# Pacing the recurrence by retention steps, and the order of a first block

## The chip, the cores and the metric

The kernel runs on the 8 cores of one Trainium2 chip. Each core runs the same program on its own data: half a prompt sequence and 16 of the 128 sampled sequences. The metric is the device time of the slowest core in microseconds (us). TensorE has two clock levels, 1.2 and 2.4 GHz; a granted clock of 1.00 is the higher one.

## The reference, cut to what matters

One layer of a hybrid decoder, then a final norm. Two groups of heads read the same projection of the normalised input: an S5 group (a linear recurrence of 64 complex states for each of 64 channel groups) and a retention group (8 heads of 128, in chunks of 128 tokens).

```python
proj = rms_norm(x, norm_mix) @ w_in
u, q, k, v, g = split(proj)                       # 1024 columns each
xs = associative_scan(lam_bar, B u);  y = Re(C xs) + D u
s5_out = gelu(y) * sigmoid(gelu(y) @ w_glu + b_glu)
# retention, for each chunk of 128 tokens
scores = (q k^T) * mask;  o = scores v + (q r) * q_decay
r = r * chunk_decay + (k * k_decay)^T v
ret_out = silu(g) * group_norm(o)
x = x + concat(s5_out, ret_out) @ w_out
x = x + swiglu_ffn(rms_norm(x));  y = rms_norm(x)
```

## The kernel before, in words

A core has 17 tiles of 128 tokens. Tiles 0 to 7 are the prefix (the first half of the prompt, whose outputs are not wanted, only its states), tiles 8 to 15 are the core's own prompt tokens, tile 16 holds the sampled tokens. Tiles 8 to 16 are the own tiles. Three blocks of the program follow each other, each with one instruction list for each engine, and a block begins when all engines have ended the one before.

The first block makes the transposed, normalised input hT and the S5 input u. In its step t ScalarE squares tile t (`norm_act_head`, L365, with the root at L367), VectorE scales it into hb (`norm_dve_scale`, L344 to L351), TensorE transposes it (`turn`, L465) and projects u of an earlier group of three tiles (`project`, L478, three, three and two chains of 16 products). ScalarE evicts both (`turned_out` L529, `u_out` L539). Between these, VectorE makes for each of 8 channel tiles the operators of the S5 recurrence (`state_in_op` and `state_out_op`, L657 to L689) in alternate steps; TensorE transposes one (L498, Wop) and multiplies the other (L508, Kop) at the end of the following step, and ScalarE evicts them at the start of the step after that (L549, L560). SP stores all to DRAM and at the end waits for every store. GpSimd loads the weights of u and makes the D diagonals (L443 to L450).

The second block is the retention loop with the S5 recurrence inside it. It goes four times (two heads each) through the 17 tiles: 68 steps n, tile t = n mod 17. Each step projects k and v of its tile (`kv_proj`, L934, 16 products of 512 columns), an own tile also q and gate (`qg_proj`, L945). The own tile of the step before (p) is transposed (L1061, waits for the rotated q from VectorE), scored (L1070) and masked (sT, L1422); that of two steps before (o) is normalised, scaled (ro, L1230) and transposed back (L1080). VectorE's order in a step is: q rotation of p, statistics and yb of o, sT of p, k rotation of n.

The S5 recurrence runs over 8 channel tiles ct, eight phases each. Phase numbers are 8 ct + r. `recurrence(n)` on TensorE has work where r is even (r = 0 and 2 `state_in`; r = 4 and 6 `y_out` of the channel tile before; r = 6 also the sampled states), on ScalarE where r is odd (evictions; GELU at r = 5 and 7), on VectorE in every phase (turns, scans, Xb). Before the change the phase number is the step number, and the phase stands near the end of each engine's step. SP loads hT four tiles ahead and the operators of the next channel tile (`operators`, `outputs`, `turns`, `states`) at fixed steps. The tables mask_t, kdec_t, qdec_t, rowm_t and gnw_t are loaded at the start of this block, and GpSimd zeroes qm and fills mhalf there.

After the 68 steps comes the GLU. The third block holds the output projection and the FFN.

## Time and profile before

| | us |
|---|---|
| median of 3 runs (2229.74 to 2231.12) | 2230.89 |
| the profiled execution's own time | 2227.82 |
| its span, slowest core (core 3) | 2226.3 |
| spans of the eight cores | 2214.3 to 2226.3 |
| TensorE busy | 1932.3 (87%) |
| VectorE busy | 897.5 (40%) |
| ScalarE busy | 478.6 (21%) |
| GpSimd busy | 277.5 (12%) |

A row of the timeline gives the start in us, the length in us, the engine, the line of the kernel, the operation, output and input with their shapes, and how many instructions were merged; in brackets stands the idle time of the engine before it and what ended it. PE is TensorE, PEld its weight load, DVE VectorE, ACT ScalarE, POOL GpSimd, SPq the DMA issues of SP. Line numbers are those of the kernel before. A row of busy times by stretch gives start and end, the length, then the busy time and the number of instructions of PE, PEld, DVE, ACT and POOL, then the granted clock of TensorE, the busy share of the DMA engines and GB/s.

### The profile page before, as it was taken

Reading aid. Unit: us, or ns where it says so; the run is one execution under the profiler, and the core shown is the slowest. Engines: PE = TensorE matmul, PEld = TensorE weight load, DVE = VectorE, ACT = ScalarE, POOL = GpSimd, SP = SyncE. Lnnn points to the kernel's source line nnn. Section 1 sums busy time; section 2 is a strip of 40 time slices with the busy share of each in tenths; the row PEclk is TensorE's granted clock in tenths of the full one; section 3 lists DMA queues with packets and bytes.
Section 4 is the critical chain, followed back from the end, with each engine's and each line's share of the span. In section 5 each row is a group of like instructions: output and inputs, shape, how many; then the busy total and the mean of one; then the engine's idle time right before and its main releaser. Section 6 shows DMA issues by size and latency. Waiting matters only on the chain.

```text
span 2226.3 us, 34663 instructions; the slowest of 8 cores (2214.3 to 2226.3 us)
## 1 busy us (share of the span) xinstructions
PE 1932.3 (87%) x12584; PEld 1062.0 (48%) x12584; DVE 897.5 (40%) x1821; ACT 478.6 (21%) x1085; POOL 277.5 (12%) x292
## 2 busy tenths in 40 slices
PE   0555574898988988979999999999999999999997
PEld 0333352444445444434455466456556546645653
DVE  7444462667666665643152410311221141132027
ACT  3333331242341441432041000000000000000014
POOL 5000001122121121121101011011001101100100
PEclk9877786998998998989999999999999999999999
DMA  9544469726846654508846497186538709636804
GB/s 193 155 140 134 140 159 227 179 97 144 217 105 188 142 142 147 157 22 193 193 45 95 55 117 76 20 114 63 51 53 100 71 6 129 61 38 91 80 1 170
DMA packets 316629, 251.02 MB, mean 113 GB/s; under 512 B 204592, under 2 KB 276144, under 8 KB 312752
## 3 DMA queue, kind: packets, MB, share of 16 engines
q0 software_dynamic: 242176, 100.67, 38.3%
q1 hardware_dynamic: 74288, 148.14, 20.8%
q8 instruction: 104, 1.70, 0.3%
q14 instruction: 61, 0.50, 0.1%
HBM read 303.28 MB, written 46.17 MB: 157 GB/s over the span
## 4 chain that ended last, share of the span: by engine, by line
PE 52%; DMA 1%; ACT 0%; issue 0%; DVE 0%; DVEq 0%; ACTq 0%; SPq 0%
PE ps L1546 31%; PE ps L1559 15%; PE ps L1523 5%; DMA xn<-xs 1%; PE ps L339 0%; DVE actT L1600 0%; ACT sil L1641 0%; ACT sqs L1648 0%; DVEq L1473 0%; ACT mixT L371 0%; DVE xn L1569 0%; ACT small L1655 0%; DVE small L1614 0%; DVE small L1617 0%; DVEq L1599 0%
## 5 line engine op out<-in xcount | busy, mean ns | idle before, releaser
L1546 PE MATMUL ps<-mixT,wgu 128*128 128x384 bf16 x4224 | 687.7, 326 | 1.5 <-ACT mixT L371 1.3
L1546 PEld LDWEIGHTS ps<-mixT,wgu 128*128 128x128 bf16 x4224 | 413.1, 98 | 275.1 <-issue 1.8
L1559 PE MATMUL ps<-w,actT 128*128 128x512 bf16 x1584 | 342.8, 379 | 9.2 <-DVE actT L1600 9.2
L1600 DVE TENSOR_TENSOR actT<-sil,ps 128x384 bf16<-128x384 f32 x132 | 73.2, 554 | 610.4 <-ACT sil L1641 610.4
L934 PE MATMUL ps<-wkv,hTc 128*128 128x512 bf16 x1088 | 266.2, 402 | 24.5 <-POOL mhalf L864 21.6
L1569 DVE TENSOR_TENSOR xn<-xn,ps 128x512 f32<-128x512 f32 x252 | 171.3, 687 | 261.0 <-PE ps L1559 176.4
L1641 ACT ACTIVATE sil<-ps 128x384 f32<-128x384 f32 x132 | 64.9, 492 | 900.8 <-PE ps L1546 900.8
L1559 PEld LDWEIGHTS ps<-w,actT 128*128 128x128 bf16 x1584 | 154.5, 98 | 196.9 <-issue 11.4
L934 PEld LDWEIGHTS ps<-wkv,hTc 128*128 128x128 bf16 x1088 | 108.0, 103 | 159.1 <-issue 56.1
L1503 POOL DMA_DIRECT2D wgu<-w_f x88 | 100.4, 1147 | 619.6 <-PE ps L1546 556.0
L465 PE MATMUL ps<-ident,hb 128*128 128x128 bf16 x272 | 31.7, 308 | 151.3 <-DVE hb L351 150.0
L478 PE MATMUL ps<-ring,wblk 128*128 128x384 bf16 (+1 forms) x768 | 142.2, 351 | 1.9 <-ACT uring L539 1.9
L945 PE MATMUL ps<-wqg,hTc 128*128 128x512 bf16 x576 | 138.2, 388 | 0.0
L1523 PE MATMUL ps<-wo,mixT 128*128 128x512 bf16 x576 | 128.1, 384 | 4.9 <-PEq L758 4.6
L478 PEld LDWEIGHTS ps<-ring,wblk 128*128 128x128 bf16 x768 | 81.8, 108 | 57.8 <-issue 25.0
L465 PEld LDWEIGHTS ps<-ident,hb 128*128 128x128 bf16 x272 | 27.6, 142 | 154.5 <-issue 154.5
L1523 PEld LDWEIGHTS ps<-wo,mixT 128*128 128x128 bf16 x576 | 56.6, 99 | 73.7 <-issue 9.1
L1208 ACT ACTIVATE kx<-ps,kdec_t 128x128 f32<-128x128 f32 x136 | 43.2, 371 | 183.5 <-PE ps L934 183.5
L945 PEld LDWEIGHTS ps<-wqg,hTc 128*128 128x128 bf16 x576 | 54.2, 99 | 55.7 <-issue 4.7
L1274 DVE TENSOR_TENSOR rA<-kx,cs_t 128x256 f32<-128x256 f32 x68 | 32.0, 471 | 95.5 <-ACT kx L1208 92.3
L974 PE MATMUL ps<-uT,Wop 32*128 32x128 bf16 x1024 | 41.1, 238 | 18.6 <-DMA uT<-uT_d 16.2
L1187 ACT ACTIVATE qkT<-ps 128x512 bf16<-128x512 bf16 x36 | 21.5, 598 | 150.6 <-PE ps L1063 150.6
(209 smaller groups left out, 1646.1 us busy)
## 6 DMA issues: line engine op xcount, KB each, us to landing
wgu<-w_f POOLq DMA_DIRECT2D x88, 512.0 KB, 8.5
hTc<-hT_d SPq DMA_DIRECT2D x68, 512.0 KB, 4.2
w<-w_f POOLq DMA_DIRECT2D x11, 2048.0 KB, 17.0
xa<-xs SPq DMA_DIRECT2D x17, 1024.0 KB, 7.0
xn<-xs SPq DMA_DIRECT2D x3, 3072.0 KB, 34.9
y<-yo SPq DMA_DIRECT2D x18, 512.0 KB, 2.7
hT_d<-ring SPq DMA_DIRECT2D x17, 512.0 KB, 7.8
wkv<-w_in POOLq DMA_DIRECT2D x8, 1024.0 KB, 17.4
```

Of the source, the lines that this page charges most:

```text
L465: ins = pe.transpose(ptb[:, kk * 128:(kk + 1) * 128], hb[t % 2][:, k * 128:(k + 1) * 128], ident[:])
L478: ins = pe.matmul(ps[m % 4][:, 0:nt * 128], wblk[ct][:, k, :], ring[g % 2][:, 0:nt, k, :], start=(k == 0), stop=(k == 15))
L934: ins = pe.matmul(ps[j % 3][:], hTc[n % 4][:, k, :], wkv[hp % 2][:, k, :], start=(k == 0), stop=(k == 15))
L945: ins = pe.matmul(ps[j % 3][:], hTc[n % 4][:, k, :], wqg[:, k, :], start=(k == 0), stop=(k == 15))
L1208: ins = a.activation(out=kx[n % 2][:, x * 128:(x + 1) * 128], in_=bank[:, x * 128:(x + 1) * 128], func=AF.Copy, scale=kdec_t[:, t, h:h + 1])
L1503: g.dma_start(out=wgu[fc % 3][:, :, x, :], in_=w_f1[:, c0:c0 + 128].rearrange("(k p) c -> p k c", p=128)).then_inc(s_wgu[fc % 3], 16)
L1523: ins = pe.matmul(ps[n % 4][:], mixT[:, k, ri * 128:(ri + 1) * 128], wo[hf][:, k, cb * 512:(cb + 1) * 512], start=(k == 0), stop=(k == 15))
L1546: ins = pe.matmul(ps[pb + x][:, 0:cn], wgu[fc % 3][:, k, x, :], h2T[:, k, c0:c0 + cn], start=(k == 0), stop=(k == 15))
L1559: ins = pe.matmul(ps[4 + cb][:], actT[k][:, ri * 128:(ri + 1) * 128], w2[:, k, cb * 512:(cb + 1) * 512], start=(k == 0), stop=(k == G - 1))
L1569: v.tensor_tensor(out=xn[:, ri, c0:c0 + 512], in0=xn[:, ri, c0:c0 + 512], in1=ps[bank][:], op=ALU.add).then_inc(s_out, 1)
L1600: v.tensor_tensor(out=actT[fi][:, c0:c0 + cn], in0=sil[n % 2][:], in1=ps[(n % 2) * 2 + 1][:, 0:cn], op=ALU.mult).then_inc(s_act, 1)
L1641: a.activation(out=sil[n % 2][:], in_=ps[(n % 2) * 2][:, 0:384], func=AF.Silu).then_inc(s_sil, 1)
```

## The change

Four parts.

1. In the first block ScalarE does the norm, `turned_out` and `u_out` of a step ahead of the eviction of Wop or Kop.
2. The tables and the gnw table are loaded, and qm and mhalf filled, in the first block (the tables at step 10 of SP's loop, gnw at step 19, the memsets behind the D diagonals on GpSimd). The buffers of the first block are moved to make room.
3. The waits for the last u stores and for the stores of turn tables and D move from the end of the first block into the second, behind the loads of tiles 0 and 1 and ahead of the first load of operators.
4. A new function `phases(n)` says which phases belong to step n: none or one in the prefix tiles (t odd), one or two in the own tiles (two where t is odd). The last phase of a step stands where it stood; the first of two stands amid the step: on TensorE behind `kv_proj`, on ScalarE behind the eviction of k and v, on VectorE between sT and the k rotation. After 17 steps 17 phases are done, as before. SP's loads of operators, turns and states follow the phases of step n - 3.

```diff
--- before.py
+++ after.py
@@ -283,17 +283,17 @@
...
-        uring = [at(base + 65536 + 6144 * i, "uring%d" % i, [128, 8, 384], BF16) for i in range(2)]
-        Cop2 = at(base + 77824, "Cring", [128, 2, 4, 9, 2, 32], BF16)
-        Bp = at(base + 91136, "Bp", [128, 8, 2, 4, 32], BF16)
-        pr = [at(base + 95232 + 2304 * i, "pr%d" % i, [128, 4, 9, 16]) for i in range(4)]
+        uring = [at(base + 144384 + 6144 * i, "uring%d" % i, [128, 8, 384], BF16) for i in range(2)]
+        Cop2 = at(base + 70656, "Cring", [128, 2, 4, 9, 2, 32], BF16)
+        Bp = at(base + 83968, "Bp", [128, 8, 2, 4, 32], BF16)
+        pr = [at(base + 100352 + 2304 * i, "pr%d" % i, [128, 4, 9, 16]) for i in range(4)]
...
@@ -395,6 +395,12 @@
                         sp.wait_ge(s_dd, 6)
                         sp.dma_start(out=DD_d.rearrange("c p x -> p c x"), in_=DD8[:].rearrange("p c i x -> p c (i x)")
                                      ).then_inc(s_esp, 16)
+                    if t == 10:
+                        for dst, src in ((mask_t, mask), (kdec_t, kdec), (qdec_t, qdec), (rowm_t, rowm)):
+                            sp.dma_start(out=dst[:], in_=src).then_inc(s_tab, 16)
+                    if t == 19:
+                        sp.wait_ge(s_Cop, 8)
+                        sp.dma_start(out=gnw_t[:], in_=gnw).then_inc(s_tab, 16)
                     if t - 3 in W_AT:
                         ct = W_AT.index(t - 3)
                         sp.wait_ge(s_wev, 2 * ct + 2)
@@ -423,10 +429,8 @@
                     sp.wait_ge(s_wsp[i], 64)
                     sp.wait_ge(s_csp[i], 64)
                     sp.wait_ge(s_ksp[i], 64)
-                    sp.wait_ge(s_usp[i], 48)
                 for i in range(6):
                     sp.wait_ge(s_hst[i], 16 * (3 if i < 5 else 2))
-                sp.wait_ge(s_esp, 48)
 
             @block.gpsimd
             def _(g):
@@ -448,7 +452,10 @@
                     if i < 2:
                         g.wait_ge(s_dd, 2 * i + 2)
                         g.tensor_tensor(out=DDf[:], in0=DDf[:], in1=DD8[:, :, i, :], op=ALU.subtract).then_inc(s_dd, 1)
+                g.memset(qm[:], 0.0).then_inc(g_qm, 1)
+                g.memset(mhalf[:], -0.5).then_inc(g_qm, 1)
                 g.wait_ge(s_dd, 6)
+                g.wait_ge(g_qm, 2)
                 g.wait_ge(n1["hb"], NT)
                 load_kv(g, 0)
 
@@ -540,6 +547,12 @@
                                      func=AF.Copy).then_inc(s_uev, 1)
 
                 for t in range(22):
+                    if t < NT:
+                        a.wait_ge(s_xa[t % 2], 16 * (t // 2 + 1))
+                        norm_act_head(a, t, xa[t % 2][:], hb[t % 2][:], n1)
+                    if 0 < t <= NT:
+                        turned_out(t - 1)
+                    u_out(t - 1)
                     if t - 2 in W_AT:
                         ct = W_AT.index(t - 2)
                         if ct >= 2:
@@ -561,12 +574,6 @@
                                                in_=ps[4 + ct % 2][q * 32:(q + 1) * 32, 0:256].rearrange("p (n c) -> p n c", n=8),
                                                func=AF.Copy)
                         ins.then_inc(s_kev, 1)
-                    if t < NT:
-                        a.wait_ge(s_xa[t % 2], 16 * (t // 2 + 1))
-                        norm_act_head(a, t, xa[t % 2][:], hb[t % 2][:], n1)
-                    if 0 < t <= NT:
-                        turned_out(t - 1)
-                    u_out(t - 1)
 
             @block.vector
             def _(v):
@@ -744,6 +751,18 @@
 
 
 
+        def phases(n, slot=None):
+
+
+            def count(j):
+                t = j % NT
+                return 1 if j >= NTIL else t % 2 if t < 8 else 1 + t % 2
+            if n < 0:
+                return []
+            first = sum(count(j) for j in range(n))
+            ph = list(range(first, first + count(n)))
+            return ph if slot is None else ph[-1:] if slot else ph[:-1]
+
         def s5_out_at(n):
 
             if n == 66:
@@ -782,9 +801,11 @@
                     sp.dma_start(out=cs_t[n % 4][:].rearrange("p h f -> p (h f)"), in_=csd[t]).then_inc(s_hTc[n % 4], 16)
 
                 tile_in(0)
-                for dst, src in ((mask_t, mask), (kdec_t, kdec), (qdec_t, qdec), (rowm_t, rowm), (gnw_t, gnw)):
-                    sp.dma_start(out=dst[:], in_=src).then_inc(s_tab, 16)
                 tile_in(1)
+
+                sp.wait_ge(s_usp[0], 48)
+                sp.wait_ge(s_usp[1], 48)
+                sp.wait_ge(s_esp, 48)
                 operators(0)
                 tile_in(2)
                 turns(0)
@@ -817,28 +838,27 @@
                             sp.dma_start(out=retp_o[2 * hp - 2:2 * hp].rearrange("x d e -> d x e"),
                                          in_=Rf[:].rearrange("p (x e) -> p x e", x=2)).then_inc(s_retp, 16)
 
-                    ct, r = divmod(n - 10, 8)
-                    if r == 0 and 0 <= ct < 7:
-                        sp.wait_ge(s_ss, ct + 1)
-                        if ct:
-                            sp.wait_ge(s_y, 3 * ct)
-                        operators(ct + 1)
-                        if ct:
-                            outputs(ct)
-                    if n == 66:
-                        sp.wait_ge(s_y, 21)
-                        outputs(7)
-                    ct, r = divmod(n - 13, 8)
-                    if r == 0 and 0 <= ct < 8:
-                        sp.wait_ge(s_ds, ct + 1)
-                        if ct < 6:
-                            turns(ct + 2)
-                        sp.dma_start(out=s5s_o[ct], in_=s5i_t[ct % 2][:].rearrange("p r j s -> p (r j s)")
-                                     ).then_inc(s_s5s[ct % 2], 16)
-                    ct, r = divmod(n - 15, 8)
-                    if r == 0 and 0 <= ct < 6:
-                        sp.wait_ge(s_s5s[ct % 2], 16 * (ct // 2 + 1))
-                        states(ct + 2)
+                    for ph in phases(n - 3):
+                        ct, r = divmod(ph - 6, 8)
+                        if r == 0 and 0 <= ct < 8:
+                            sp.wait_ge(s_ss, ct + 1)
+                            if ct:
+                                sp.wait_ge(s_y, 3 * ct)
+                            if ct < 7:
+                                operators(ct + 1)
+                            if ct:
+                                outputs(ct)
+                        ct, r = divmod(ph - 9, 8)
+                        if r == 0 and 0 <= ct < 8:
+                            sp.wait_ge(s_ds, ct + 1)
+                            if ct < 6:
+                                turns(ct + 2)
+                            sp.dma_start(out=s5s_o[ct], in_=s5i_t[ct % 2][:].rearrange("p r j s -> p (r j s)")
+                                         ).then_inc(s_s5s[ct % 2], 16)
+                        ct, r = divmod(ph - 11, 8)
+                        if r == 0 and 0 <= ct < 6:
+                            sp.wait_ge(s_s5s[ct % 2], 16 * (ct // 2 + 1))
+                            states(ct + 2)
                 sp.wait_ge(s_ds, 8)
                 sp.dma_start(out=s5p_o, in_=s5pf).then_inc(s_fino, 16)
                 sp.wait_ge(a_R, 36)
@@ -860,9 +880,6 @@
                                     op=ALU.mult).then_inc(g_vm, 1)
 
                 load_qg(g, 0)
-                g.memset(qm[:], 0.0).then_inc(g_qm, 1)
-                g.memset(mhalf[:], -0.5).then_inc(g_qm, 1)
-                g.wait_ge(g_qm, 2)
                 g.wait_ge(s_tab, 80)
                 for n in range(NTIL + 2):
 
@@ -1045,6 +1062,8 @@
                     p, o = n - 1, n - 2
                     if n < NTIL:
                         kv_proj(n)
+                    for ph in phases(n, 0):
+                        recurrence(ph)
                     if real(p):
                         m = rth(p)
                         last = p % NT == 16
@@ -1092,7 +1111,8 @@
                             ins = pe.matmul(ps[7][:, X], kh[p % 2][:, X], vh[p % 2][:, X], start=(t == 0 and x == 0),
                                             stop=(t == 15), skip_group_check=True)
                         ins.then_inc(p_kv, 1)
-                    recurrence(n)
+                    for ph in phases(n, 1):
+                        recurrence(ph)
                     if real(p):
                         pe.wait_ge(d_sT, m + 1)
                         if m:
@@ -1218,6 +1238,8 @@
                                 a.wait_ge(p_o, rth(n - 2) + 1)
                         a.activation(out=(vS if t == 16 else vh[n % 2])[:], in_=bank[:, 256:512], func=AF.Copy
                                      ).then_inc(a_v, 1)
+                    for ph in phases(n, 0):
+                        recurrence(ph)
                     if real(o):
                         m = rth(o)
                         hp, t = tile(o)
@@ -1248,7 +1270,8 @@
                         if m >= 2:
                             a.wait_ge(d_y, m - 1)
                         a.activation(out=sg[m % 2][:], in_=bank[:, 256:512], func=AF.Silu).then_inc(a_sg, 1)
-                    recurrence(n)
+                    for ph in phases(n, 1):
+                        recurrence(ph)
                 a.wait_ge(s_ds, 8)
                 for n in range(24):
                     cn = FT[n // 8][1]
@@ -1422,6 +1445,8 @@
                         v.tensor_tensor(out=sT[m % 2][:], in0=ps[4][:, 256:512].rearrange("p (x t) -> p x t", x=2),
                                         in1=mask_t[:, int(p % NT == 16), :].unsqueeze(1).broadcast_to([128, 2, 128]),
                                         op=ALU.mult).then_inc(d_sT, 1)
+                    for ph in phases(n, 0):
+                        recurrence(ph)
                     if n < NTIL:
                         hp, t = tile(n)
                         v.wait_ge(a_k, n + 1)
@@ -1434,7 +1459,8 @@
                             if real(n - 2):
                                 v.wait_ge(p_tr, rth(n - 2) + 1)
                         rotary((kS if t == 16 else kh[n % 2])[:], kx[n % 2][:], n, kd)
-                    recurrence(n)
+                    for ph in phases(n, 1):
+                        recurrence(ph)
                     for hp, i in sample_items(n):
                         sample_state(hp, i)
                 for i in range(8):
```

## Rows read from the trace of the kernel before

**Rows 1.** Busy time by stage (stretch, length, then each engine's), TensorE's granted clock, DMA.

```profile
63.09:300.19 237.10, 143.28 (x928) 89.82 (x929) 103.25 (x144) 88.89 (x138) 0.00 (x0) 0.76 0.43 134
...
355.38:379.45 24.07, 14.80 (x99) 7.41 (x99) 1.19 (x3) 2.19 (x4) 0.00 (x0) 0.66 1.11 248
...
379.45:999.60 620.15, 537.32 (x4529) 284.04 (x4526) 399.28 (x1017) 217.52 (x616) 123.67 (x157) 0.93 0.56 143
...
1038.78:2226.30 1187.52, 1164.76 (x6528) 632.74 (x6528) 296.68 (x457) 124.24 (x252) 110.47 (x101) 0.99 0.59 80
```

**Rows 2.** Waits in 63.09 to 300.19: engine, tile, released by: total, times, longest.

```profile
PE ps L465 <- DVE hb L351: 93.4, 13, 7.4
...
ACT Wring L549 <- PE ps L498: 78.9, 7, 13.0
```

**Rows 3.** Timeline of one step of the first block.

```profile
201.32 0.41 PE L508 MATMUL ps<-Cring,Bq 128*32 128x256 bf16 x8
...
201.91 1.54 ACT L560 ACTIVATE Kring<-ps 32x256 bf16<-32x256 f32 x4 [10.92 <-PE ps L508]
...
203.47 1.91 ACT L365 ACTIVATE hb<-xa 128x2048 bf16<-128x2048 f32 x1
...
205.58 0.15 DVE L344 TENSOR_SCALAR small<-small 128x1 f32<-128x1 f32 x1 [9.71 <-ACT hb L365]
...
206.48 2.35 DVE L351 SCALAR_TENSOR_TENSOR hb<-xa,small,gam 128x2048 bf16<-128x2048 f32 x1 [0.18 <-DVE small L347]
...
209.18 1.86 PE L465 MATMUL ps<-ident,hb 128*128 128x128 bf16 x16 [7.45 <-DVE hb L351]
```

**Rows 4.** Timeline: an operator's last instruction, the norms of tiles 4 and 16.

```profile
68.15 0.75 DVE L689 SCALAR_TENSOR_TENSOR Cring<-pr,pr 64x576 bf16<-64x576 f32 x1
...
78.77 0.15 DVE L344 TENSOR_SCALAR small<-small 128x1 f32<-128x1 f32 x1 [9.86 <-ACT hb L365]
...
296.68 0.15 DVE L344 TENSOR_SCALAR small<-small 128x1 f32<-128x1 f32 x1 [10.68 <-ACT hb L365]
```

**Rows 5.** Timeline: one chain of the u projection at full clock.

```profile
310.89 2.77 PE L478 MATMUL ps<-ring,wblk 128*128 128x384 bf16 x16
```

**Rows 6.** Timeline: VectorE and GpSimd beside each other in the first block.

```profile
24.78 2.35 DVE L351 SCALAR_TENSOR_TENSOR hb<-xa,small,gam 128x2048 bf16<-128x2048 f32 x1
...
26.07 3.96 POOL L438 MEMSET Cring<- 128x4608 bf16 x1
...
27.13 6.55 DVE L632 COPY LPr<-cf 128x32 f32<-128x32 f32 x1
```

**Rows 7.** Timeline of the seam between the first and second block.

```profile
340.49 0.57 SPq L420 DMA_DIRECT2D E_d<-E8s  x1
...
348.62 0.33 SPq L781 DMA_DIRECT2D hTc<-hT_d  x1
...
353.90 0.74 SPq L764 DMA_DIRECT2D uT<-uT_d  x1
...
369.43 3.93 PE L974 MATMUL ps<-uT,Wop 32*128 32x128 bf16 x64 [9.12 <-DMA uT<-uT_d]
```

**Rows 8.** Busy time by stretch in the retention loop: prefix, own, prefix.

```profile
504.83:567.38 62.55, 52.95 (x479) 28.63 (x477) 41.69 (x98) 16.18 (x48) 13.47 (x16) 0.86 0.70 167
...
567.38:656.86 89.48, 82.03 (x685) 43.01 (x683) 61.53 (x164) 38.65 (x108) 18.06 (x26) 1.00 0.62 154
...
656.86:725.12 68.26, 54.75 (x477) 30.54 (x478) 43.06 (x98) 15.35 (x45) 13.92 (x15) 0.85 0.71 173
```

**Rows 9.** One own step: its busy times, and its timeline.

```profile
463.96:472.44 8.48, 7.96 (x50) 3.95 (x48) 4.83 (x15) 2.84 (x10) 0.93 (x2) 1.00 0.22 75
...
469.81 0.42 DVE L1422 TENSOR_TENSOR sT<-ps,mask_t 128x256 bf16<-128x256 f32 x1 [2.97 <-PE ps L1070]
...
474.93 0.42 DVE L1274 TENSOR_TENSOR rA<-qx,cs_t 128x256 f32<-128x256 f32 x1
...
476.69 0.27 PE L1061 MATMUL ps<-ident,qh 128*128 128x128 bf16 x2 [0.64 <-DVE qh L1277]
```

14 lines of the change are left out of this document (7 added, 7 removed).

## The prediction, as it went on record before the changed kernel ran

> **What bounds the kernel now.** The first view to read is the table of busy time by stage [rows 1]. The reader sees four stages on one core. From 63 to 300 us, the steady part of the first block, TensorE is busy for 143.3 of 237.1 us and its granted clock is 0.76. From 379 to 1000 us, the retention loop, it is busy for 537.3 of 620.2 us at clock 0.93. From 1039 us on it is busy for 1164.8 of 1187.5 us at 0.99, and no line of that stage is in the change. So the first block is the loosest stage, the seam after it comes next, and the retention loop has 83 us of idle time and some 43 us of low clock (0.07 x 620).
>
> The second view is the waits of the first block [rows 2]: TensorE waits 93.4 us for the normalised tile hb (13 times, once a tile), and ScalarE waits 78.9 us in seven places for the transposes of Wop (the seven evictions of Kop in between are alike). The third view shows one such step in order of time [rows 3]: TensorE ends its step with the Kop product at 201.3, ScalarE evicts it at 201.9 (1.54 us), only then squares the next tile (203.5, 1.91 us), VectorE scales it (206.5, 2.35 us), and TensorE goes on at 209.2 after 7.45 us idle. The two engines take turns, because ScalarE's queue has the eviction of what TensorE made last ahead of the norm of the next tile. VectorE's norm of tile 4 begins at 78.8 and of tile 16 at 296.7 [rows 4]: 217.9 us for 12 steps, 18.16 us each.
>
> **First block, order of ScalarE.** The change puts norm, hT and u evictions ahead of the Wop or Kop eviction. The norm of tile t+1 then stands behind TensorE's step t-1 and not behind step t. I count each engine's work for a step.
> VectorE: 103.3 us busy over 13 steps [rows 1] is 7.9; inside the norm 0.6 more is idle (from 205.58 to 206.48 with 0.3 of work in it, rows 3) and about 0.3 between the operator's dependent steps: 8.8 us.
> TensorE at full clock: 16 products of 384 columns take 2.77 us [rows 5]; steps 3 to 15 have 35 such chains, 97 us, and 13 turns at half of 1.86 us [rows 3] are 12 us, operators 8 us: 117 us, less about 0.1 of overlap for each chain: 8.7 us a step.
> ScalarE: 88.9 us over 13 steps, 6.8 us [rows 1], plus half a microsecond of waiting inside the norm.
> The chain over two steps: end of TensorE's step t-1, eviction 1.9, square 2.1, statistics, root and reciprocal 0.9, scale 2.4, turn, and a step of three chains of 9.1: 17 us with latencies, 8.5 a step. Four limits between 7.3 and 8.8 us lie so close that they will not all be met. TensorE will idle a little after its two-chain steps, and a stretch at half clock costs half its length. I take 9.6 us a step; the ends are 8.8 and 11.5 (TensorE at the old mean clock: 8.7/0.76). 12 steps save 12 x (18.16 - 9.6) = 102.7 us. Ahead of them the norm of tile 4 no longer waits for the first Wop eviction: VectorE finishes its operator at 68.9 and could begin at 69.1 instead of 78.8 [rows 4], another 9.7. **Sum 112 us; ends 90 and 122.** DMA does not undo it by bytes: share 0.43 of 18.2 us is 7.8 us of all engines for one step [rows 1], under 9.6, though at 0.8 busy. The xa load has nearly two steps to land.
>
> The memsets of qm and mhalf move into this block, at about 41.8, behind the D diagonals on GpSimd, where VectorE computes coefficients that every later step follows. The qm memset has 4096 elements; the one of 4608 took 3.96 us [rows 6], so it is 3.5 us. In [rows 6] VectorE's copy into LPr is blocked for 6.55 us while memsets and D products run, but the two-input scale (24.78, 2.35 us, as long as the 2.35 in rows 3) is not longer although the memset starts within it, nor is the memset. The coefficients at 41.8 are two-input products. I take 0; the ends are 0 and 3.5. The Trainium skill, SBUF — State Buffer, section Who interferes with whom, says that a VectorE instruction with two SBUF inputs contends with a GpSimd one that reads SBUF and not with one that only writes it; by that rule the memset costs nothing here, where a plain lock on either engine would add 3.5 us. The mask and decay tables, issued at step 10 of SP, and gnw at 19 take SP's queue about 0.5 us each, and SP is a step ahead of need. The moved buffers only change addresses: 0.
>
> **Seam.** VectorE's turn tables end the block as before (43 us after the norm of tile 16, with no wait on TensorE in it): 0. Their store is issued at 340.5, and the next block's first load follows at 348.6 [rows 7]: 8.1 us, of which all but about a microsecond is the wait for landing. It is now waited for in the next block behind two tile loads. Those loads queue behind 2 MB of store, so the first tile lands at about 351 on the old scale, not at once; TensorE started at 355.4 and starts at 351. Then it stood for uT (9.12 us in rows 7): uT was issued at 353.9 and landed 15.5 us later among the other loads. Now it is issued at about 350, with 0.8 MB of tables gone and the wqg load begun 7 us earlier: it lands at about 365.5. The phase that needs it stands at the end of tile 1, after two projections (11 us: the 24.1 us of tiles 0 and 1 in rows 1 less 9.1 of idle and 3.9 of phase, so at 362). It ends at 369.4, and tile 2 begins there and not at 379.45: **10 us; ends 4 and 16**.
>
> **Retention loop, new pacing.** Before, each step holds one phase. Now the eight prefix tiles have four and the nine own tiles thirteen (by the code 1 and 2 in turn, so three in two tiles), the first of two amid the step.
> Prefix: the two stretches in [rows 8] took 62.6 and 68.3 us (of three alike), mean 65.4; TensorE is busy for 53.0 and 54.8 at clock 0.86 and 0.85. Taking the loss of clock off leaves 44.4 us of work at full clock. Two TensorE phases of some 2.9 us move out: 38.6. What remains idle: ro, qkT and the sample states in the first tiles after the own ones, where no projection covers them, 8 us; low clock 4. So 50.6, 14.8 less, three times 44 us; the first head pair gives 1. VectorE paced prefix tiles: k rotation and a phase are 4.7 us [rows 9] to a projection of 3.6 (the chain of rows 5 by 512/384, less overlap). With half its phases it paces them no more.
> Own tiles (one such stretch: TensorE busy for 82.0 of 89.5 us, rows 8, so little to win): 5.8 us of TensorE phases come in for each of three head pairs and 2.3 in the first, 20 us. Then the stalls. In [rows 9] the step that starts at 463.96 has its score product masked at 469.8, then VectorE turns k (1.3), does one phase (until 474.9, 3.4 us), turns q, and TensorE gets it at 476.7, 0.64 late. With two phases q is 3.4 us later. If TensorE's part of the two is at the end of the step it covers 2.2 to 3.7 of that: 0.9 late. If it is amid the step, it delays the scores as well and covers nothing: 3.9 late. Eight of the sixteen double steps are of each kind: 38 us. Half of it is old lateness no longer paid in the single steps and the clock loses little: I take 14 us net beyond the 20. So 45 - 34 = **11 us faster; ends 45 faster (q's lateness hidden by the projection) and 20 slower (38 paid in full, with low clock behind it)**. The operator loads follow phases one tile later in SP's loop; SP waits there with the tile loads three ahead: 0, or up to 5 once.
>
> **Sum.** 112 + 10 + 11 = 133 us off the profiled execution's own time of 2227.8 (span 2226.3), 2094.8; the median of the runs lies 3.1 above it, so 2098.
>
> **Rivals.**
> (a) The clock holds the first block: idle after two-chain steps keeps it at 0.76. Then 11.5 us a step and 80 + 9.7 = 90 us there, 2120. For it: every idle stretch of 7 us was followed by half clock; against it: the idle left is under 3 us.
> (b) The retention loop gains its 45: 2064. For it: half of the double steps hide the second phase behind a projection; against it: VectorE is then the longer engine in own tiles (two steps of 4.7 of work and 1.3 of waiting for the scores and three phases of 3.4 are 22.2; TensorE has twice 8.5 and one and a half phases of 2.9, 21.3).
> (c) Own tiles lose in full: 20 slower there, 2129.
> (d) The new order does nothing, because the late eviction holds TensorE's banks as long as the early one held the norm: only seam and loop, 2210. Against it: the eviction has a whole TensorE step until its bank is wanted.
> (e) Slower than before: amid the step the phase stalls ScalarE's ro and VectorE's k rotation together, at all sixteen double steps. Without any such stall the change is worth 112 + 10 + 45 - 20 = 147 us, so it decides from 9.2 us for each; at 10 us the time is 13 above 2231, 2244. The largest stall that a q rotation caused is of the order of a phase, 3.4 us.
>
> **How the numbers follow.** Forecast 0.45, (a) 0.22, (b) 0.13, (c) 0.14, (d) 0.03, (e) 0.03. The range takes in (a), (b) and (c) with some of the unknown of the first block: 2060 to 2142. A measurement of this kernel tells 0.2%, 4.5 us, from no change. Faster by over 0.2%: all but (e) and a sliver, 0.95; same 0.02; slower 0.03.
>
> **What would show it.** Turns of tiles in the first block 9 to 10 us apart with the waits for hb under 2 us a step, clock over 0.9; the scale of tile 2 as early as now; the first projection about 3 us after the store of the turn tables would have landed; prefix stretches near 51 us; in own tiles waits for qh of 3 to 4 us every fourth step. The prediction is wrong if the first block keeps over 12 us a step, or if own tiles grow by more than 12 us a head pair.

## The result: 3% faster, and a retention loop that grew where it was to shrink

The changed kernel takes 0.969 of the time before (95% interval 0.9671 to 0.9709). Its undisturbed executions took 2159.9, 2161.8 and 2163.2 us against 2231.0; two others, with the clock of one die down, are left out of every comparison, and that is why the plain median of its runs (2225 us) says nothing. The forecast was 2098 us with a range of 2060 to 2142. The gain is 69 us and not 133, and the time lies 20 us above the range.

Busy times by stretch of the changed kernel, columns as in [rows 1]: steady part of the first block, seam (tiles 0 and 1), retention loop from tile 2 to its end, last stage.

```profile
64.58:181.57 116.99, 113.45 (x929) 74.04 (x929) 103.65 (x145) 87.16 (x137) 0.00 (x0) 1.00 0.90 277
...
234.61:246.28 11.67, 11.24 (x99) 5.45 (x100) 2.37 (x6) 3.08 (x7) 0.00 (x0) 0.84 1.09 242
...
246.28:931.03 684.75, 558.80 (x4527) 289.02 (x4527) 395.47 (x1014) 224.28 (x619) 123.58 (x157) 0.89 0.56 132
...
970.43:2158.30 1187.87, 1164.77 (x6528) 632.76 (x6528) 296.74 (x456) 123.87 (x252) 110.47 (x101) 0.99 0.61 80
```

The last stage is unchanged to 0.4 us. The same 929 instructions of the first block take 117.0 us at clock 1.00 where they took 237.1 at 0.76 [rows 1], and tiles 0 and 1 take 11.7 where they took 24.1. The loop takes 684.8 where it took 620.2: 64.6 us longer. TensorE's idle time in it went from 82.8 to 126.0 us (+43), and what it lost by running at half clock while it was busy from 38.4 to 58.3 us (+20). What is left, the work at full clock, is the same to 2 us: the same products in another order.

**First block.** One step in order of time, then TensorE's and ScalarE's largest waits in it (total, times, longest).

```profile
101.53 1.52 ACT L573 ACTIVATE Kring<-ps 32x256 bf16<-32x256 f32 x4
103.07 1.91 ACT L365 ACTIVATE hb<-xa 128x2048 bf16<-128x2048 f32 x1
...
106.48 0.15 DVE L344 TENSOR_SCALAR small<-small 128x1 f32<-128x1 f32 x1 [0.17 <-DVE Cring L696]
...
107.38 2.35 DVE L351 SCALAR_TENSOR_TENSOR hb<-xa,small,gam 128x2048 bf16<-128x2048 f32 x1 [0.18 <-DVE small L347]
...
110.92 1.06 PE L472 MATMUL ps<-ident,hb 128*128 128x128 bf16 x16
```
```profile
PE ps L472 <- DVE hb L351: 10.2, 5, 6.7
...
ACT small L367 <- DVE small L344: 20.8, 13, 3.0
```

The turns shown (tile 8 into hT) start without idle ahead of them, 1.2 us after hb is ready, and take 1.06 us for 16 where they took 1.86 at half clock [rows 3]. TensorE waits 10.2 us for hb, 6.7 of it once ahead of tile 3, and not 93.4 [rows 2]. What paces the block now is VectorE: its norm begins when its own operator is done (0.17 us idle, released by Cring), and ScalarE waits for VectorE's statistics. It is busy for 103.65 of 117.0 us. TensorE, busy for 113.45 of them, has little room left either.

**Seam.** DMA issues and TensorE's first work; then the first wait inside the loop.

```profile
221.49 0.57 SPq L426 DMA_DIRECT2D E_d<-E8s  x1
223.04 0.51 SPq L800 DMA_DIRECT2D hTc<-hT_d  x1
...
232.71 0.42 SPq L783 DMA_DIRECT2D uT<-uT_d  x1
234.61 8.88 PE L951 MATMUL ps<-wkv,hTc 128*128 128x512 bf16 x32 [23.22 <-DMA cs_t<-csd]
244.00 1.07 PE L991 MATMUL ps<-uT,Wop 32*128 32x128 bf16 x32
...
261.85 5.46 PE L951 MATMUL ps<-wkv,hTc 128*128 128x512 bf16 x16 [7.77 <-DMA cs_t<-csd]
```

The store of the turn tables is issued at 221.5 where it was at 340.5 [rows 7]. The first load follows after 1.6 us and not 8.1. From the store to tile 2 it takes 24.8 us and took 39.0: 14.2 less. TensorE's first phase (twice x32, one of the two shown) stands behind tiles 0 and 1, and no wait for uT is ahead of it, where 9.12 us of waiting stood behind tile 0.

**Retention loop.** Prefix tiles 2 to 7 of the first head pair; then a prefix stretch, an own stretch and the next prefix stretch, which answer [rows 8].

```profile
246.28:284.58 38.30, 27.47 (x174) 12.71 (x173) 8.97 (x21) 5.65 (x19) 0.00 (x0) 0.87 0.94 238
...
393.50:445.75 52.25, 43.30 (x324) 22.26 (x322) 33.86 (x77) 13.44 (x43) 14.53 (x16) 0.93 0.77 165
445.75:563.81 118.06, 99.40 (x844) 51.22 (x839) 69.02 (x183) 44.04 (x115) 17.16 (x25) 0.88 0.54 132
563.81:623.35 59.54, 46.89 (x322) 23.67 (x322) 33.14 (x77) 12.53 (x40) 13.19 (x15) 0.86 0.65 136
```

The prefix stretch fell from 62.6 to 52.3, the next from 68.3 to 59.5; the own stretch between them rose from 89.5 to 118.1, its clock from 1.00 down to 0.88. Summed tile by tile:

| stretch | length before, after | idle | half clock | half clock while busy |
|---|---|---|---|---|
| prefix tiles from tile 2 on | 229.1, 203.2 | 38.9, 39.7 | 30.7, 22.2 | 27.6, 18.1 |
| own tiles | 391.1, 481.6 | 44.0, 86.2 | 13.6, 52.8 | 10.8, 40.2 |

"Half clock", here and below, is the time of the tiles times one minus their granted clock. A part of it falls into waits and so stands under idle too. The last column counts only the time in which TensorE was busy, and only it may be added to the idle time: own tiles went from 44.0 + 10.8 + 336.3 of work at full clock to 86.2 + 40.2 + 355.1. So 19 us of work came in, 42 of idle time and 29 of half clock.

What TensorE waited for in the loop, then the first of these lines for that own stretch alone, then the longest wait of all, in the last head pair:

```profile
PE ps L1080 <- DVE qh L1300: 52.4, 16, 6.0
PE ps L1099 <- ACT ro L1252: 18.8, 10, 3.3
PE ps L991 <- DMA uT<-uT_d: 13.1, 2, 10.3
```
```profile
PE ps L1080 <- DVE qh L1300: 14.7, 4, 5.4
```
```profile
813.10 3.92 PE L991 MATMUL ps<-uT,Wop 32*128 32x128 bf16 x64 [10.30 <-DMA uT<-uT_d]
```

Before, the loop waited 29.5 us for qh, in 21 places of at most 3.2 us, 17.3 for ro and 7.1 for uT. Now it is 52.4 for qh, in 16 places of up to 6.0. In own tiles alone the waits for qh went from 25.8 to 49.0. Those for uT stood in prefix tiles; all 13.1 us now stand in own tiles. The 10.30 us wait belongs to phase 56, the first of a double step. The operators that it needs replace those that phase 54 has used, one step earlier, and this load of uT, issued at 793.6, landed after 19.1 us, where the seven others took 6.7 to 10.8. The 64 products behind the wait run at half clock too.

A double step whose TensorE phase lies amid the step, timeline of TensorE and VectorE:

```profile
313.85 3.61 PE L951 MATMUL ps<-wkv,hTc 128*128 128x512 bf16 x16
317.39 1.07 PE L991 MATMUL ps<-uT,Wop 32*128 32x128 bf16 x32
...
322.02 0.42 DVE L1445 TENSOR_TENSOR sT<-ps,mask_t 128x256 bf16<-128x256 f32 x1 [2.62 <-PE ps L1089]
322.37 1.48 DVE L1313 TENSOR_TENSOR rt<-wzr,E 128x512 f32<-128x512 f32 x2
325.19 0.92 DVE L1297 TENSOR_TENSOR rA<-kx,cs_t 128x256 f32<-128x256 f32 x1 [0.26 <-issue]
326.89 1.48 DVE L1313 TENSOR_TENSOR rt<-wzr,E 128x512 f32<-128x512 f32 x2
331.77 0.43 DVE L1297 TENSOR_TENSOR rA<-qx,cs_t 128x256 f32<-128x256 f32 x1 [0.38 <-DVE s5i_t L1407]
...
333.53 0.37 PE L1080 MATMUL ps<-ident,qh 128*128 128x128 bf16 x2 [5.27 <-DVE qh L1300]
333.91 3.57 PE L962 MATMUL ps<-wqg,hTc 128*128 128x512 bf16 x8
```

VectorE waits 2.62 us for the scores, behind TensorE's phase; then it does a phase (322.4 to 325.2), turns k, does the second phase (326.9 to 331.8) and turns q last. TensorE stands still for 5.27 us, and the products behind the wait run at half clock: eight of 512 columns take 3.57 us, in a chain that takes 3.61 for sixteen at full clock in the first row.

### The profile page after: what moved, and what is told of

Same layout as the page of the kernel before. It is cut to its first block, busy times and chain, and to the rows that moved or that the text cites. A ratio compares the mean times of both kernels' runs of the same rounds, so it can differ in the third digit from the quotient of the medians.

```text
span 2158.3 us, 34671 instructions; the slowest of 8 cores (2151.8 to 2158.3 us)
## 1 busy us (share of the span) xinstructions
PE 1918.5 (89%) x12584; PEld 1048.4 (49%) x12584; DVE 896.4 (42%) x1821; ACT 486.5 (23%) x1091; POOL 277.3 (13%) x292
## 3 DMA queue, kind: packets, MB, share of 16 engines
q1 hardware_dynamic: 74288, 148.14, 22.3%
## 4 chain that ended last, share of the span: by engine, by line
PE 54%; ACT 0%; issue 0%; DVE 0%; DVEq 0%; ACTq 0%
PE ps L1572 32%; PE ps L1585 16%; PE ps L1549 6%; PE ps L339 0%; DVE actT L1626 0%; ACT sil L1667 0%; ACT sqs L1674 0%; DVEq L1499 0%; ACT mixT L371 0%; DVE xn L1595 0%; ACT small L1681 0%; DVE small L1640 0%; DVE small L1643 0%; DVEq L1625 0%; ACTq L1666 0%
## 5 line engine op out<-in xcount | busy, mean ns | idle before, releaser
L1529 POOL DMA_DIRECT2D wgu<-w_f x88 | 100.4, 1147 | 620.2 <-PE ps L1572 556.0
L962 PE MATMUL ps<-wqg,hTc 128*128 128x512 bf16 x576 | 158.4, 428 | 0.0
L485 PE MATMUL ps<-ring,wblk 128*128 128x384 bf16 (+1 forms) x768 | 121.5, 318 | 0.0
L485 PEld LDWEIGHTS ps<-ring,wblk 128*128 128x128 bf16 x768 | 74.7, 98 | 41.7 <-issue 1.1
L962 PEld LDWEIGHTS ps<-wqg,hTc 128*128 128x128 bf16 x576 | 59.7, 109 | 67.6 <-issue 25.7
L472 PE MATMUL ps<-ident,hb 128*128 128x128 bf16 x272 | 21.2, 240 | 62.5 <-DVE hb L351 61.2
L1297 DVE TENSOR_TENSOR rA<-kx,cs_t 128x256 f32<-128x256 f32 x68 | 32.1, 472 | 102.3 <-ACT kx L1228 96.9
L1207 ACT ACTIVATE qkT<-ps 128x512 bf16<-128x512 bf16 x36 | 21.5, 597 | 212.2 <-PE ps L1082 212.2
L1445 DVE TENSOR_TENSOR sT<-ps,mask_t 128x256 bf16<-128x256 f32 x36 | 15.3, 425 | 121.6 <-PE ps L1089 121.6
L901 POOL TENSOR_TENSOR sg<-sg,gnw_t 128x256 f32<-128x256 f32 x36 | 30.5, 848 | 242.3 <-ACT sg L1272 242.3
```

The costliest lines, as they stand in the source:

```text
L485: ins = pe.matmul(ps[m % 4][:, 0:nt * 128], wblk[ct][:, k, :], ring[g % 2][:, 0:nt, k, :], start=(k == 0), stop=(k == 15))
L962: ins = pe.matmul(ps[j % 3][:], hTc[n % 4][:, k, :], wqg[:, k, :], start=(k == 0), stop=(k == 15))
L1297: v.tensor_tensor(out=A, in0=x4, in1=cs, op=ALU.mult)
L1529: g.dma_start(out=wgu[fc % 3][:, :, x, :], in_=w_f1[:, c0:c0 + 128].rearrange("(k p) c -> p k c", p=128)).then_inc(s_wgu[fc % 3], 16)
```

## The experiments

All ratios are to the kernel before on the same chip, with the 95% interval; 0.001 is 2.2 us. "Own" and "prefix" are the sums of the table above for the run. The changed kernel has own 481.6 (idle 86.2, half clock 52.8) and prefix 203.2. The runs were made on several chips, on which the kernel before took 2231 to 2236 us, so a difference of a few us between two traces says little.

**The parts, each alone.** The change in three: the pacing with everything that follows `phases`, ScalarE's order in the first block, and the rest (tables, memsets, store waits, buffers).

First, the change with its pacing taken out:

```diff
             def count(j):
                 t = j % NT
-                return 1 if j >= NTIL else t % 2 if t < 8 else 1 + t % 2
+                return 1
```

> The changed kernel with one phase in every step, as before; order of the first block, seam and tables as changed. From tile 2 to the output projection the changed kernel took 65 us more than the one before, although it began 133 us earlier. Theory (the pacing loses it, by double steps in own tiles): 2162 - 65 = 2097 us, 0.940 of before, and no wait for the q rotation over 3.3 us. Rival (the loop is slower because it starts among other loads or with other tables, whatever the pacing): 2150 to 2162 us.

0.9397 (0.9373 to 0.942), 2097 us. The loop, its two stretches that answer [rows 8], and the wait for qh in the loop:

```profile
251.98:865.80 613.82, 532.09 (x4529) 280.52 (x4526) 398.55 (x1017) 217.01 (x616) 123.95 (x156) 0.94 0.59 145
...
383.80:446.49 62.69, 53.04 (x479) 28.74 (x477) 41.67 (x98) 16.14 (x48) 13.57 (x16) 0.86 0.70 168
446.49:535.95 89.46, 82.03 (x685) 43.02 (x683) 61.49 (x164) 38.55 (x108) 18.11 (x26) 1.00 0.63 153
...
PE ps L1080 <- DVE qh L1300: 28.9, 20, 3.2
```

The own stretch is back at 89.5 us and clock 1.00, the prefix stretch at 62.7. Own is 390.9 (idle 43.9, half clock 12.2), prefix 222.9. Tile 2 begins at 252.0, 5.7 us later than in the changed kernel: TensorE's first phase stands behind tile 0, waits 1.7 us for uT there, and the next projection runs at half clock (6.0 us). The loop is 70.9 us shorter. The pacing as a whole costs 65 us (59 to 72, both intervals taken together); without it the change is 6% faster than before, as the theory had it.

Then the pacing alone on the kernel before:

```diff
+        def phases(n, slot=None):
...
-                    recurrence(n)
+                    for ph in phases(n, 1):
+                        recurrence(ph)
```

> The kernel before with the new pacing alone. Theory (the pacing costs the same whatever stands ahead of it): 65 us slower from tile 2 on, less some 3 at the seam for the later first phase: 2231 + 62 = 2293 us, 1.028. Rival (the pacing is harmful only in company with the earlier start): within 20 us of before.

1.0226 (1.0206 to 1.0246): 50 us slower than before, 12 less than the theory. Own 485.9 (idle 91.9, half clock 51.2), prefix 197.3, and tile 2 begins at 373.9, 5.5 us earlier. The loss in own tiles is there in full without the other parts; it isn't a collision with them. What differs is the prefix: by the traces the pacing gains 31.8 us there on the kernel before, and 19.7 beside the other parts. That is 12 of the 15 us between 50 and 65; the rest is no more than the spread.

The order of ScalarE alone:

```diff
+                    if t < NT:
+                        a.wait_ge(s_xa[t % 2], 16 * (t // 2 + 1))
+                        norm_act_head(a, t, xa[t % 2][:], hb[t % 2][:], n1)
...
                     if t - 2 in W_AT:
```

> The kernel before with ScalarE's new order in the first block alone. In the changed kernel the store of the turn tables came 119 us earlier. Theory (all of that is the order; the later stages do not give any of it back): 2231 - 118 = 2113 us, 0.947. Rival (the memsets and tables moved out of the way share in it, or the loads of the loop now collide): 2120 to 2135 us.

0.9469 (0.9446 to 0.9492): 118 us faster (113 to 124), as the first block had shown and the theory had it.

The rest of the change alone:

```diff
-                    sp.wait_ge(s_usp[i], 48)
...
-                sp.wait_ge(s_esp, 48)
...
+                sp.wait_ge(s_usp[0], 48)
+                sp.wait_ge(s_usp[1], 48)
+                sp.wait_ge(s_esp, 48)
```

> The kernel before with the tables, memsets and store waits moved alone (and the buffers that this needs). In the changed kernel tile 2 began 133 us earlier, 14 more than the store of the turn tables. With one phase a step the phase that needs uT stands in tile 0, which took 6 us of those 14 back in the run with one phase each. Theory: 2231 - 9 = 2222 us, 0.996. Rival (the longer seam only hides other loads): within 3 us of before.

0.9977 (0.9963 to 0.9992): 5 us (2 to 8), between the theory's 9 and the rival's 3. In its trace tile 2 begins at 373.7 and not at 379.45, 5.7 us earlier. So of the 14 us that the seam gained in the changed kernel some 6 belong to these edits, another 5 to the pacing, which puts TensorE's first phase one tile later, and some 3 to both together. The three parts alone give -118, -5 and +50, together -73, against -69 measured, the same within the intervals.

**Which part of the pacing stalls.** In this one TensorE does all its phases at the end of the step, VectorE and ScalarE as in the change:

```diff
                     if n < NTIL:
                         kv_proj(n)
-                    for ph in phases(n, 0):
-                        recurrence(ph)
...
-                    for ph in phases(n, 1):
+                    for ph in phases(n):
                         recurrence(ph)
```

> The changed kernel with TensorE doing both phases of a double step at the end of its step; VectorE and ScalarE keep theirs amid. Theory (TensorE's phase amid the step delays the scores and with them VectorE's second phase and the next q rotation): the eight waits of 3.9 to 6.0 us after double steps whose first phase is TensorE's fall to about 1 us, 38 to 8 us, and the low clock behind them goes (8 x 3.4 us): 2162 - 57 = 2105 us. Rival (VectorE simply has more work than TensorE in own tiles, wherever TensorE's phase stands): waits of 3 us or more stay, 2150 to 2165 us.

0.9501 (0.9477 to 0.9525), 2120 us, 15 above the theory's number and 30 below the rival's. The eight waits behind the double steps of this kind were 38.3 us in the change (3.9 to 6.0 each) and are 12.2 now: six of them shrink to 0 to 1.9, two stay at 3.7 and 4.2. A wait of 4.4 behind a double step of the other kind, which was 4.3 in the changed kernel, stays too. Own 449.0 (idle 65.2, half clock 35.7). The own stretch that was 118.1:

```profile
439.23:544.27 105.04, 92.94 (x842) 49.14 (x838) 69.14 (x183) 44.23 (x115) 17.33 (x25) 0.95 0.60 145
```

TensorE's phase amid the step costs 42 us (35 to 49) of the 65. The rest has to do with two phases in a step at all, and with the wait for uT, which is still 12.7 us in own tiles.

**Fewer double steps.** One phase in each step but none in the first prefix tile and two in the first own tile:

```diff
-                return 1 if j >= NTIL else t % 2 if t < 8 else 1 + t % 2
+                return 1 if j >= NTIL else 0 if t == 0 else 2 if t == 8 else 1
```

> The changed kernel with another pacing: no phase in tile 0 of each head pair, two in tile 8, one in all others. Tile 8 has no q rotation, scores or statistics. Theory (only a double step with the full own work stalls, and tile 0 has stalls of its own that a phase makes longer): 2 to 4 us less than with one phase each for each head pair, 2085 to 2095 us. Rival (any double step costs a stall of 4 us and the low clock behind it): 2097 + 4 x 7 = 2125 us.

0.9476 (0.9433 to 0.9518), 2114 us, above the theory and 11 under the rival. Three of the four double steps are followed by a wait of 3.0 to 4.1 us for qh, and in one TensorE waits 4.3 for uT. Own 409.3 (idle 55.8, half clock 18.9), and prefix 227.7, where one phase in each step has 222.9. Even one moved phase a head pair costs 18 us (7 to 28).

**Is it the clock or the wait?** TensorE is given 32 spare products in each of the eight places, ahead of the wait for q:

```diff
+                        two = phases(p)
+                        if len(two) == 2 and two[0] % 2 == 0:
+                            pe.wait_ge(a_R, m + 1)
+                            for k in range(32):
+                                pe.matmul(ps[7][:, 256:512], ...)
                         pe.wait_ge(d_q, m + 1)
```

> The changed kernel with 32 spare products of 256 columns (3.4 us, into columns of PSUM that nothing reads) on TensorE ahead of the wait for the q rotation, in the eight steps that follow a double step whose first phase is TensorE's. They fit inside waits of 3.9 to 6.0 us. Theory (half clock follows each such wait and costs 3.4 us more for it): clock stays at 1.00 there, 2162 - 8 x 3.4 = 2135 us, with the tiles' own order unchanged. Rival (the clock falls for another reason, or the stall is all the loss): 2158 to 2165 us.

0.9619 (0.9602 to 0.9635), 2146 us, 16 less than the changed kernel (10 to 21) and 11 above the theory. Half clock in own tiles goes from 52.8 to 29.0, 24 us off where the theory wanted 27, but own falls by 11.8 only, to 469.8. The same own stretch and the wait in the loop:

```profile
444.56:555.62 111.06, 98.88 (x891) 55.23 (x900) 68.75 (x183) 44.02 (x115) 17.57 (x25) 0.95 0.57 136
...
PE ps L1086 <- DVE qh L1306: 22.6, 16, 4.3
```

The spare products take 3.65 us in each place, 29 in all, and they fit: with the waits for q that remain in own tiles (18.7) they fill 47.9 us, where those waits were 49.0. While TensorE is busy, half clock costs 21.5 us and not 40.2. Of these 18.7 us own tiles keep 11.8. The rest went into other waits, among them 3.6 us more for uT and 2.1 for ScalarE's copy of the state, for which the spare products are made to wait. So half clock is a part of the loss and not the larger one: own tiles are still 79 us longer than before.

**Better places.** Double steps only where neither of VectorE's phases is one of the long ones (4.8 us to a mean of 3.5), and TensorE's phases at the end:

```diff
-                return 1 if j >= NTIL else t % 2 if t < 8 else 1 + t % 2
+                if j >= NTIL or t < 8:
+                    return 1 if j >= NTIL else t % 2
+                return 2 if t in ((8, 10, 12, 14), (8, 9, 11, 13), (8, 11, 13, 14), (8, 10, 12, 13))[j // NT] else 1
```

> The changed kernel with four phases in the prefix tiles and thirteen in the own ones still, but the double steps chosen: one of them at tile 8 of each head pair, and none that holds one of VectorE's long phases (numbers 9, 25, 33, 41, 49, 57, 65, of 4.8 us where others take 3.4); TensorE does both phases at the end of a step. The waits for q of over 3 us that stayed when only TensorE's phase was moved (3.7, 4.4 and 4.2 us) all followed a double step with a long phase. Theory (those two things make a double step stall): no wait for q over 3 us behind a double step, own tiles 449 - 22 us, 2120 - 22 = 2098 us. Rival (a double step gives VectorE too much whichever phases it holds): 2112 to 2120 us.

0.9647 (0.9632 to 0.9661), about 2152 us: the theory fell, and the time is above its rival's too. Its waits in the loop and after it:

```profile
PE ps L1080 <- DVE qh L1300: 45.1, 20, 4.5
...
PE ps L993 <- DMA uT<-uT_d: 22.1, 3, 15.3
```

The waits that the theory named did nearly go: one of the sixteen double steps is followed by a wait for q of over 3 us (4.5, behind tile 8), the others by 2.9 at most. But the sum behind double steps stayed (21.3 us, against 22.3 with TensorE's phases at the end), and the seven long phases, now in single steps, are followed by 19.2 us, where two of them had 5.7. So a long phase makes q late in a single step too, and the waits for qh are 45.1 us, against 34.1. The waits for uT are 22.1, against 12.7: phases 55 and 56 now share tile 8 of the last head pair, one step behind phase 54, and TensorE waits 15.3 us there for a load that lands 20.5 us after its issue.

**q first.** One phase in each step, and VectorE turns q of the next step before it does the phase:

```diff
                         rotary(qh[m % 2][:], qx[m % 2][:], p, qd)
+                    for ph in phases(n - 1, 1):
+                        recurrence(ph)
```

> The changed kernel with one phase each step, and VectorE's phase moved from the end of its step to behind the q rotation of the next step. Theory (the waits for q are VectorE's order alone: the rotation queues behind a phase): the waits for q, some 27 us in all, fall under 5 us, the statistics come 3.4 us later and give 5 to 10 us back as waits for ro: 2097 - 15 = 2082 us. Rival (VectorE is late with everything, so the wait only changes its name): 2095 to 2110 us.

0.9429 (0.941 to 0.9448), 2104 us, against 0.9397 with the phase where it was: 7 us more (0 to 14), as the rival had it. The waits of TensorE in the loop:

```profile
PE ps L1099 <- ACT ro L1252: 40.1, 23, 5.6
...
PE ps L1080 <- DVE qh L1300: 2.6, 1, 2.6
```

The wait for qh went from 28.9 to 2.6 us, that for ro from 17.2 to 40.1. It changed its name: what VectorE does behind its phase is late, q before, the statistics that ro needs now.

Both together, placed double steps and q first:

> The chosen double steps and TensorE's phases at the end, as in the run before the last, with VectorE's last phase of a step moved behind the q rotation of the next. Theory (the prefix keeps its 20 us and the own tiles lose only what VectorE's total needs): 10 us under the better of the two, 2075 to 2088 us. Rival (in own tiles VectorE, with 13 phases, is the longer engine, and any order pays it): 2095 us or more.

0.9575 (0.9556 to 0.9594), 2136 us, own 460.2 (idle 63.9, half clock 45.8). The time is the rival's: none of the orders tried makes the double steps free.

**Is it VectorE's work?** The change with 12 of VectorE's large instructions left out in each of the eight channel tiles, so its S5 output is not the reference's. Of the two turns two of four products and both sums are gone, of the eight scans four; in the loop VectorE's instructions go from 1014 to 918. (The expectation counts 13.)

```diff
                     if half == 0:
-                        tt(rt1[:], wz[:, 1], es_, ALU.mult)
-                        tt(rt2[:], wz[:, 0], es_, ALU.mult)
                         tt(wz[:, 0], wz[:, 0], ec, ALU.mult)
-                        tt(wz[:, 1], wz[:, 1], ec, ALU.mult)
                     else:
-                        tt(wz[:, 0], wz[:, 0], rt1[:], ALU.add)
-                        tt(wz[:, 1], wz[:, 1], rt2[:], ALU.subtract)
+                        tt(wz[:, 1], wz[:, 1], ec, ALU.mult)
...
-                    for r in range(2):
+                    for r in range(1):
```

> The changed kernel with 13 of VectorE's large instructions for each channel tile left out (three of four products and one of two sums of each turn, and one of the two scans each time), about 9.8 us for a channel tile, 1.2 us a phase, 63 us over the 52 phases of the own tiles. TensorE's and ScalarE's work and all waits are the same. The S5 states are then not the reference's. Theory (with thirteen phases VectorE is the longer engine in own tiles, and its total sets their pace): own tiles fall by 40 to 60 us with the low clock, 2162 - 50 = 2112 us. Rival (the stalls come from where TensorE's phase stands and from latencies between engines, not from VectorE's total): under 20 us less, 2142 us or more.

0.9448 (0.9404 to 0.9492): 54 us (43 to 65, both intervals taken together) less than the changed kernel, as the theory had it, own 439.0 (idle 60.3, half clock 28.7). VectorE's busy time in own tiles fell from 286 to 239 us.

The same instructions left out with one phase in each step:

> The same instructions left out of the changed kernel with one phase in each step. Theory (with one phase a step TensorE is the longer engine nearly everywhere): only the waits for q, 29 us, can go and some low clock, 2097 - 20 = 2077 us, so the leaving out is worth less than half of what it is worth with the new pacing. Rival (VectorE paces both): as much less as with the new pacing, about 2050 us.

0.9293 (0.9224 to 0.9363): 23 us (7 to 39) less than with them, as the theory had it, own 382.8, prefix 210.1. VectorE's busy time in own tiles fell from 253 to 217 us. The waits for qh in the loop, first with the change's pacing, then with one phase each:

```profile
PE ps L1080 <- DVE qh L1300: 30.4, 10, 5.5
```
```profile
PE ps L1080 <- DVE qh L1300: 16.5, 7, 3.1
```

In own tiles 47 us of VectorE's work are worth 43 under the new pacing (481.6 to 439.0), and 36 are worth 8 under the old (390.9 to 382.8; there 13 more fall in the prefix tiles). VectorE is busy for only 69.0 of the 118.1 us of an own stretch, yet its time counts there. The trace of the double step shows why: it stands between the scores and q. Leaving instructions out shortens VectorE's sum and this chain alike, so that it is the chain and not the sum is argued from the busy share, not tested by itself.

## Why the prediction was wrong, point by point

| part | forecast | measured |
|---|---|---|
| first block | -112 (-122 to -90) | -119.0 |
| seam, up to tile 2 | -10 (-16 to -4) | -14.2 |
| prefix tiles | -45 | -25.9 |
| own tiles | +34 | +90.5 |
| loop in sum | -11 (-45 to +20) | +64.6 |
| last stage | 0 | +0.4 |

**First block: right, with the margin on the wrong side.** The norms of tiles 4 and 16, as in [rows 4]:

```profile
70.58 0.15 DVE L344 TENSOR_SCALAR small<-small 128x1 f32<-128x1 f32 x1 [0.17 <-DVE Cring L696]
...
177.69 0.15 DVE L344 TENSOR_SCALAR small<-small 128x1 f32<-128x1 f32 x1 [0.17 <-DVE Cring L696]
```

The step is 8.93 us, close to the limit of 8.8 that VectorE's sum gave; most of the 0.8 added for limits that lie close together was not spent. The twelve steps gave 110.8 us for 102.7, and the earlier norm of tile 4 gave 8.2 for 9.7. Rival (a), the clock at 0.76, did not come: once the idle stretches of 7.45 us were gone, the clock was 1.00. Rival (d) fell with it.

**Memsets: right at 0.** GpSimd's and VectorE's rows of the first block:

```profile
27.11 8.06 DVE L639 COPY LPr<-cf 128x32 f32<-128x32 f32 x1
...
27.56 3.96 POOL L442 MEMSET Cring<- 128x4608 bf16 x1
...
43.11 3.51 POOL L455 MEMSET qm<- 128x4096 bf16 x1
44.62 0.29 DVE L128 TENSOR_TENSOR LPr<-LPr 128x128 f32<-128x128 f32 x1
```

The memset of qm takes 3.51 us as worked out, and a two-input product of VectorE that starts within it takes 0.29 us, as its like at 202.5 does with GpSimd idle. The copy at 27.11 is held for 8.06 us, as its like in [rows 6]. The Trainium skill, SBUF — State Buffer, section Who interferes with whom, gives the rule by which the product had to be free beside a memset; on this the trace agrees.

**Seam: right in its order, most of its sizes off.** The phase stands where the prediction put it. TensorE started 13.1 us behind the store and not 10.5. But the two projections took 8.9 us and not 11, the phase, at full clock, 2.3 and not 3.9, and the wait for uT that the prediction kept ahead of the phase did not come: uT had landed before it was asked for. That 14.2 came for 10 is the sum of these, of both signs.

**Prefix tiles: the size was off.** The term of 50.6 us a stretch came out as 52.3, 59.5 and 53.1, and the first head pair lost 7.4 us (38.3 against 30.9 for tiles 2 to 7) where it was to gain one. It waits there 7.8 and 2.6 us for the cosine table of a tile, at a DMA share of 0.94. This loss is not the pacing's: these tiles take 38.4 us with one phase in each step, 37.5 with ScalarE's order alone, 38.1 with the rest alone, and 32.1 with the pacing alone. So either of the other two parts brings it, and half of what the seam gained is lost again right behind it, a term that the prediction does not have. In the later stretches the 8 us of idle and 4 of half clock that it left came out as 9.0, 12.6 and 7.3 of idle and 3.4, 8.5 and 5.1 of half clock; the waits for ro and for the sample states stayed.

**Own tiles: the step that failed.** Its mechanism was in the prediction, and the price of the waits was near: "3.9 late" behind each of eight double steps and 0.9 behind the others, 38 us in all. The trace has 5.27, 4.22, 5.41, 4.09, 3.90, 5.09, 5.96 and 4.32 behind the first kind, 38.3 us, and 9.8 behind the second, 48 in all. Then came the sentence "Half of it is old lateness no longer paid in the single steps and the clock loses little: I take 14 us net". The first half of it nearly held: the waits for qh in own tiles grew by 23 us net. The second did not: half clock while TensorE is busy costs 29 us more. About half of the half-clock time in own tiles lies at the nine waits for q of 3.9 us or more, and a fifth at the two waits for uT. The third miss is "SP waits there with the tile loads three ahead: 0, or up to 5 once": in own tiles TensorE waits 13 us for uT, 10.3 once. With smaller waits the idle time of own tiles is 42 us more, where 14 stood. The moved work was right, 20 in the forecast and 19 measured. In numbers: 56 us off in own tiles, of which 29 is the clock and 28 idle time, less 1 of work.

The bound of "20 slower (38 paid in full, with low clock behind it)" was no bound. It had the words and no price for them: 45 of prefix gain stayed whole in it, and the half clock behind the waits was not summed. Rival (e) had the right sign in this part and its decision point, 9.2 us for each double step. Measured is 90.5 less the 20 of moved work, over sixteen, 4.4 us: too little to make the kernel slower, though the pacing alone is slower by 2%. Rival (b) named the reason, VectorE as "the longer engine in own tiles", but only as an argument against a gain. Its sum, 22.2 to 21.3 us for two steps, would have given 0.9 us for each double step; the two steps that begin at 313.85 take 28.1, of which VectorE is busy for 18.4. It left out that VectorE's second phase and the next q wait for scores that TensorE's own phase has made late, and the half clock behind.

The test that the prediction set, own tiles growing by more than 12 us a head pair, came out at 22.6 (14 to 29).

## What to carry to other kernels

When work is moved between stages, follow the chain of dependences of the stage that receives it through every engine that does a part of it, and count the waits and not only the busy time. In the own tiles VectorE was busy for 61.5 of 89.5 us, less than TensorE with 82.0, and still had no room where the work was put, between the scores and q. Look also at the loads that the moved work waits for: their buffers come free later and are wanted sooner. Price a wait of some microseconds on TensorE with the half clock behind it; here 42 us more of idle time brought 29 of half clock. And time the parts of a change apart: two of three here were worth 123 us alone, the third took 65 back, and the version without it, at 2097 us, beats both kernels.

## What the runs showed of the hardware

In each of the nine waits for q of 3.9 to 6.0 us in own tiles, or within 1 us of its end, TensorE's clock fell from 2.4 to 1.2 GHz, and so it did in the wait of 10.3 us for uT. An own stretch with waits of at most 2.6 us stayed at 1.00 (the version with one phase a step). But the length of a wait does not decide alone: the prefix stretch of 0.86 in [rows 8] has none over 2.5 us, though several close together.

Spare products in eight of these waits brought the clock back (half clock 52.8 to 29.0 us), but own tiles fell by 11.8 us only.

VectorE's one-input copy of 32 elements, begun 0.45 us ahead of GpSimd's memset of 3.96 us, ended only after 8.06 us, 3.6 us behind that memset's end and together with the third GpSimd instruction from there:

```profile
33.20 1.91 POOL L447 TENSOR_TENSOR DDf<-ident_f,dsm_t 128x1024 f32<-128x1024 f32 x1
...
36.44 2.12 POOL L454 TENSOR_TENSOR DDf<-DDf,DD 128x1024 f32<-128x1024 f32 x1
36.59 2.04 DVE L132 TENSOR_TENSOR LPr<-LPr,pr 128x32 f32<-128x32 f32 x1
```

The last row is a two-input product of VectorE of a size that takes 0.2 us elsewhere (200 to 201 us). Beside a product of GpSimd, which reads what it multiplies, it takes 2.04 us, where the one beside the memset of qm was not held.
